# Six of every choice's eight heads move into the first 92 picks of the phase that gathers them

### What is the reference?

```python
def peer_ffn(h, w_q, sub_keys, expert_u, expert_v):
    q = (h @ w_q).reshape(bn, sn, PEER_HEADS, 2, PEER_DQ // 2)
    scores = jnp.einsum('bshpd,hpnd->bshpn', q, sub_keys)
    s, i = lax.top_k(scores, PEER_TOPK)                       # 16 of 128, two halves
    cand_s = s[..., 0, :, None] + s[..., 1, None, :]          # 256 candidates
    cand_i = i[..., 0, :, None] * N_KEYS + i[..., 1, None, :]
    top_s, pos = lax.top_k(cand_s, PEER_TOPK)
    idx, gate = take_along(cand_i, pos), softmax(top_s)
    a = gelu(einsum('tkd,td->tk', expert_u[idx], h)) * gate   # 128 picks a token
    return einsum('tk,tkd->td', a, expert_v[idx])

for l in range(2):
    x = x + g_m * mixer(l, modulated_norm(x))                 # attention
    x = x + g_f * peer_ffn(modulated_norm(x), ...)
return rms_norm(x, final_norm_g)
```

### Which lines change?

Every phase now starts with 92 picks beside which the last 50 of the 82 ticks of its own choice are spread. The picks 92 to 247 have the body for the next half (attention, output, norms) and the first 32 ticks of the next choice, which hold its heads 0 and 1. The first phase is handled in the same loop as the others, so VectorE adds rows there by the same rule (every second pick before attention, two of three from attention on). The costs given for a tick of a choice are made equal (16.0). The load of the sixth modulation row, once a part of its own, is issued behind the choice's weights.

```diff
-            if half:
-                parts.append(second_rows_part(nc, b, kit, 5, 6, ready))
...
-                    choice_part(nc, ins, b, kit, 1, half, s_chosen, 30.0)]
+                    choice_part(nc, ins, b, kit, 1, half, s_chosen, 16.0, rows=None if half else (5, 6, (s_y_added, 4)))]
...
-            phases = [layer0_parts(1) + [choice_part(nc, ins, b, kit, 0, 1, s_chosen, 26.0, rows=(0, 5))],
+            phases = [layer0_parts(1) + [choice_part(nc, ins, b, kit, 0, 1, s_chosen, 16.0, rows=(0, 5, None))],
...
+CHOOSING = 92
...
         chosen = FINE * (2 + FIRST_HEADS)
         plan.before(ticks_in(lead) + chosen)
-        plan.spread(choice.costs[chosen:], 0, PICKS - 2 * TOPK + 6)
-        (end,) = plan.spread(costs_of(phases[0]), PICKS - 2 * TOPK + 6, PHASE - LEAD, ticks_in(phases[0][:-1]))
-        halves, thirds = [], [(PICKS, end)]
-        for f in range(1, len(phases)):
-            first = f * PHASE + LAG + 4
-            attended = next((i for i, part in enumerate(phases[f]) if part.attends), 0)
-            middle, end = plan.spread(costs_of(phases[f]), first, (f + 1) * PHASE - LEAD, ticks_in(phases[f][:attended]),
-                                      ticks_in(phases[f][:-1]))
+        halves, thirds, rest = [], [], choice.costs[chosen:]
+        for f, phase in enumerate(phases):
+            first, until = f * PHASE + CHOOSING, (f + 1) * PHASE - LEAD
+            plan.spread(rest, f * PHASE, first)
+            body, following = (phase[:-1], phase[-1].costs) if f < len(phases) - 1 else (phase, [])
+            attended = next((i for i, part in enumerate(body) if part.attends), 0)
+            middle, end = plan.spread(costs_of(body) + following[:chosen], first, until, ticks_in(body[:attended]),
+                                      ticks_in(body))
+            rest = following[chosen:]
             if attended:
                 halves.append((first + ADD_LAG, middle))
                 thirds.append((middle, end))
```

More of the change, by code:

```diff
@@ L734, in product_part @@
     return Part(cost + [1], pe_program, reader("act"), reader("dve"), sp_program, early)
[L737 to L753, removed]
 def load_second_rows(sp, b, kit, first, last):
@@ L1233, in sp_program @@
             sp.wait_ge(s_chosen, heads0 + H - 1)
+            if rows[2] is not None:
+                sp.wait_ge(rows[2][0], rows[2][1])
             load_second_rows(sp, b, kit, rows[0], rows[1])
@@ L1888, in layer1_parts @@
                 ready = (s_y_added, 2 * (half + 1))
-                rows_ready = None if half else (kit.s_rows_in, 16 * kit.rows)
+                rows_ready = (kit.s_rows_in, 16 * kit.rows)
                 parts = [norm_part(nc, b, kit, half, b.mod[:, 0, :], b.mod[:, 1, :], ready, rows_ready),
                          projection_c_part(nc, ins, b, kit, half)]
-                if half:
-                    parts.append(second_rows_part(nc, b, kit, 5, 6, ready))
                 return parts + [
```

### Where does the old version spend its time?

The page is one execution under the profiler, slowest core; times in us unless marked ns, Lnnn a source line. Parts: engine busy times, 40 slices in busy tenths (PEclk is TensorE's granted clock), DMA queues, the critical chain, the costliest instruction groups (busy, mean ns, idle before and its releaser), DMA issues. The chain is left out here.

```text
span 3397.7 us, 29518 instructions
## 1 busy us (share of the span) xinstructions
PE 2739.1 (81%) x8452; PEld 1510.8 (44%) x8452; DVE 2349.1 (69%) x5509; ACT 1151.6 (34%) x3396; POOL 1165.7 (34%) x1085
## 2 busy tenths in 40 slices
PE   5797788799788779777889779885899777777776
PEld 4574544355555347443444347444444332222222
DVE  7775778767779955776788854886588954455444
ACT  1141233377423322632233322772233322322222
POOL 0110244322233333234444433343344443333332
PEclk9899899997899889778999989878999999999999
DMA  8782799987899899899999999899999999999997
GB/s 320 270 286 93 284 418 417 376 295 250 316 410 359 336 387 403 341 357 404 407 417 407 408 376 398 348 360 354 402 418 414 407 406 421 414 421 407 422 421 329
DMA packets 266716, 1247.27 MB, mean 367 GB/s; under 512 B 20117, under 2 KB 106533, under 8 KB 135351
## 3 DMA queue, kind: packets, MB, share of 16 engines
q0 software_dynamic: 156064, 1106.97, 81.2%
q1 hardware_dynamic: 110482, 138.36, 11.4%
q10 hardware_dynamic: 8, 0.06, 0.0%
HBM read 1243.18 MB, written 7.36 MB: 368 GB/s over the span
## 5 line engine op out<-in xcount | busy, mean ns | idle before, releaser
L1569 PE MATMUL psum<-space 128*128 128x512 f32 x3456 | 1715.3, 635 | 402.1 <-ACT space L1613 358.8
L1703 POOL DMA_INDIRECT space<-in_peer_uv,expert x1024 | 1133.0, 1106 | 1968.4 <-PE psum L1569 1420.8
L1644 DVE CUSTOM_DVE_ANT_0 space<-space,h 128x1024 f32<-128x1024 f32 x1024 | 1249.0, 1223 | 754.4 <-DMA space<-in_peer_uv,expert 717.0
L1569 PEld LDWEIGHTS psum<-space 128*128 128x128 f32 x3456 | 661.0, 200 | 1221.9 <-issue 599.8
L1602 ACT ACTIVATE space<-space 128x2 f32<-128x2 f32 x512 | 103.9, 203 | 1578.1 <-DVE space L1644 1576.7
L713 PE MATMUL psum<-space 128*128 128x256 f32 (+2 forms) x1584 | 375.3, 395 | 66.4 <-DMA space<-in_w_out_c 30.6
L713 PEld LDWEIGHTS psum<-space 128*128 128x128 f32 x1584 | 307.7, 197 | 148.0 <-issue 64.7
L1613 ACT ACTIVATE space<-ident,space 128x128 f32<-128x128 f32 x864 | 298.6, 387 | 3.2 <-PE psum L1569 2.2
L1248 PE MATMUL psum<-space 128*128 128x256 f32 x1024 | 264.9, 388 | 10.4 <-DVEq L574 7.9
L1248 PEld LDWEIGHTS psum<-space 128*128 128x128 f32 x1024 | 200.6, 196 | 138.1 <-issue 108.9
L1605 ACT ACTIVATE space<-space,gate 128x1 f32<-128x1 f32 x1024 | 245.6, 287 | 16.8
(11 more groups left out here) (181 smaller groups left out, 1817.9 us busy)
## 6 DMA issues: line engine op xcount, KB each, us to landing
space<-in_peer_w_q SPq DMA_DIRECT2D x32, 1024.0 KB
space<-in_ada_w SPq DMA_DIRECT2D x12, 2048.0 KB, 15.8
space<-in_ada_w POOLq DMA_DIRECT2D x24, 1024.0 KB, 5.6
space<-in_w_in_c SPq DMA_DIRECT2D x24, 1024.0 KB
space<-in_peer_uv,expert POOLq DMA_INDIRECT x1024
space<-in_w_out_ab SPq DMA_DIRECT2D x8, 1024.0 KB
space<-skewed SPq DMA_DIRECT2D x32, 256.0 KB
space<-in_w_out_c SPq DMA_DIRECT2D x8, 1024.0 KB
```

What stands on the lines that cost most here:

```text
L1569: last = nc.tensor.matmul(b.bank[part][:, :], b.diag2[:, n % DIAGS, :], b.pairs[:, p % PAIRS, 1, part * BANK:(part + 1) * BANK], start=(p ...
L1644: dve.tensor_tensor_reduce(out=row, in0=row, in1=b.h[:, tile(q), :], scale=1.0, scalar=0.0, op0=ALU.mult, op1=ALU.add, accum_out=b.dots2[: ...
L1703: pool.indirect_dma_start(out=b.pair_rows[q % PAIRS], out_offset=None, in_=ins["peer_uv"], in_offset=bass.IndirectOffsetOnAxis(ap=b.expert ...
```

### How fast was the old version?

| what | value |
|---|---|
| median of three runs | 3394.79 us (3391.5 to 3400.48) |
| the profiled execution's own time | 3399.53 us |
| its span in the trace | 3397.7 us |
| PE busy | 2739.1 us, 81% |
| DVE busy | 2349.1 us, 69% |
| ACT busy | 1151.6 us, 34% |
| HBM over the span | 368 GB/s |
| the indirect gathers' queue | 1106.97 MB, 81.2% of 16 engines |

### What was predicted before the run?

The prediction took transfers as every phase's floor (422 GB/s with gathers alone) and compute as the bound in the first phase's second part; 62 us there plus 10 us from the middle phases gave 3395 - 72 = 3323 us, range 3270 to 3375.

### What happened to the run time?

Change in run time: -1.6%.

The changed kernel takes 3336.47 us (median of 4 runs, 3329.26 to 3343.05) against 3393.4 us: ratio 0.9835, 95% interval 0.9807 to 0.9863, or about 56 us less (57 by the medians). The profiled execution took 3332.64 us with a span of 3330.7 us, 67.0 us less than the span before.

What follows compares the result with a forecast made beforehand.

Steps and rivals of the forecast that it cites:

- The first phase's term: First phase: six heads leave and attention gets more picks per tick, so about half of 128 us, 62 us, comes back.
- shortfall of 128 us: First phase, profile slices 8 to 15: against 420 GB/s they lack 1.50 slices of 84.9 us, about 128 us.
- The middle phases' term: Second and third phase: each gives six heads and takes six; better pacing brings 10 us.
- Nearly free in its new place: Start of the next phase: choice beside gathers should cost almost nothing, as it ran at 418 GB/s with fewer picks per head.
- six heads' weights: First and last phase: about 7 MB, costing some 16 us of transfers in the last and saving as much in the first.
- The ring: At three phase starts: might wait about 20 us each for six heads due just before the gathers that need them.
- The strongest way to slower: Three phase starts: ring waits about 20 us each, attention stays compute-bound, returns only 30 us; about 3425 us; slower 0.07.

### Why was the prediction right, and where its sum was not?

The forecast was 3323 us, with a range of 3270 to 3375, from 62 us back in the first phase and 10 us in the two middle ones, with nothing for the last. The kernel takes 3336.47 us, ratio 0.9835 (0.9807 to 0.9863). Between the two profiled executions the first phase gave back 70 us and the middle ones 7, and the last cost 10: 67 us, of which the medians show 57.

**The main cause.** The first phase carried fourteen heads of choice beside 256 picks, and there the transfer queue idled most: its second half ran at a DMA share of 0.89 and 334 GB/s for 448 us. With eight heads it runs at 0.97 and 376 GB/s for 386 us, and the phase ends 70 us earlier (1132 us and not 1202 us; 8 us of that come in its first half). It is also a condition that every later phase hands its own six heads on: with the first border alone moved, the first phase ended 67 us earlier, the second went from 761 to 832 us, and the total was 1.0003 of before.

**How the 70 us are made up.** The heads' engine work: leaving out the search and most of the projection of those six heads, in the old plan, made the kernel 29 us faster and the first phase 32 us shorter, where the choice runs (354 to 405 GB/s from 1000 to 1200 us). It left out the projection of six heads, though only that of four leaves the phase, so it is rather too much. Attention's pace: putting it back on 48 picks, with the heads still moved, cost 20 us of the gain and 31 us of the first phase, at 278 GB/s. Transfers: 5.0 MB fewer pass through this phase (the weights of two heads and the modulation rows); by 420 GB/s that is 12 us. The first two were run each by itself; the third is computed, and that the three add up (75 against 70) is argued, since no run had them together in one kernel.

**The first phase's term was right in kind and a little small:** 62 us forecast, 70 in the trace. The reasons given, VectorE saturated in the choice and attention on too few picks, are the two that the runs bear out. The size was in part luck: it was half of a shortfall of 128 us against 420 GB/s, and no row was behind the half.

**The middle phases' term is not settled.** It expected 10 us from better pacing, where slices of the profile fell short of 420 GB/s by 82 us. The two phases went from 761.3 and 776.0 to 759.6 and 770.6 us, 7 us in all, and a phase that an edit left alone differed by as much between two executions. Their DMA share was 0.98 and 0.97 before: the queue was busy, and its 393 and 387 GB/s were little room. With only the last border moved, TensorE was busy 77 us less in the third phase, which got 17 us shorter; the last phase then took 656 for 645 us.

The Trainium skill, "Perfetto Trace Analysis", section "Identifying the Most-Contended Engine", advises to judge DMA by HBM utilization rather than by occupancy, as 16 engines make occupancy misleading. In this kernel it was the other way round. Against the 420 GB/s of gathers alone, the 387 GB/s of the third phase suggested 61 us of room, the share of 0.97 only 23 us; with the last border alone moved that phase became 17 us shorter (the kernel 0.9982 of before).

**"Nearly free in its new place" holds only with a condition.** The forecast took it from a later choice that ran at 418 GB/s. A phase with eight heads does run at the transfers' pace, but one with fourteen does not: that is the 832 us of the second phase above. In the last phase, whose VectorE had been busy half the time (321 of 647 us), the work was nearly free: the phase took 645 to 649 us in four kernels without the six heads and 654 to 656 us in four with them.

**The weights were mis-sized.** The forecast let six heads' weights, about 7 MB and 16 us, pass from the first phase to the last. The loads run ahead of the search, and the trace shows only two heads' weights, 2.36 MB or 5.6 us by 420 GB/s, behind each border. The forecast let the two cancel and put the last phase at nothing. The saving in the first phase is part of its 70 us, and the last grew by 8 us on the mean of these eight kernels (10 us between the two profiled ones), so the sum lacks that term.

**The ring did not wait for heads at the phase starts.** The strongest way to slower gave 20 us at each of three. GpSimd's waits for expert numbers rose from 104.6 to 105.5 us in all, with one new wait of 1.7 us.

**Two side changes show no gain of their own.** With VectorE's added rows in the first phase put back to the old window (47 of the 63 rows that it had gained) the kernel took 3331.49 us, ratio 0.9827 (0.9808 to 0.9847). With the even costs alone, and no head moved, it took 3413.72 us, ratio 1.0064: pacing helped only once work had left. The third side change, the sixth modulation row loaded behind the choice's weights, was not run by itself.

The Trainium skill, "DMA: Bandwidth & Descriptors", section "Issuing engines are not separate DMA queues", says that transfers issued by any engine share the same 16 DMA engines and interleave. The trace agrees: the weights are issued by SyncE and the gathers by GpSimd, and in the changed kernel's last phase the stretch from 2700 to 2750 us, with a head's weights loaded beside the gathers, moved 421 GB/s, no more than gathers alone (422).

### What carries over to other kernels?

Before moving work between stages that all run beside one transfer stream, write down the queue's busy share of each stage: idle share times length is a first guess at what relief can bring, and no bound. Here 0.11 of 448 us is 49 us, and that half of the phase became 62 us shorter, with 12 us of transfers gone; 0.03 of 776 us is 23 us, and 17 us came. The shortfall against 420 GB/s says 92 and 61 us: GB/s below the peak at a nearly full share is little room. A shift to the next stage pays only if that stage can pass on as much, down to one whose engines are idle; with the first border alone moved, nothing was gained. Look also at which parts of the work really move: what is loaded ahead stays behind. And a stage's parts should get their turns by what they cost: attention squeezed into 48 picks starved the ring, and the lighter picks behind it gave back only a part.

### What was not expected of the hardware?

TensorE's granted clock fell where its work was thinned out, and the time did not rise with that. In the third phase with six heads taken away the mean was 0.82 in place of 0.91, with TensorE busy 565 in place of 642 us, and the phase was 17 us shorter; of the two levels, 2.4 and 1.2 GHz, it must have stood more often at the lower. In the first phase's second half of the changed kernel it was 0.84. With TensorE adding more of the rows there it was 0.92, with 344.55 in place of 314.41 us of busy time, and the stretch took the same time, 389.5 us against 385.8 us:

```profile
735.00:1125.00 390.00, 344.55 (x1201) 195.47 (x1200) 279.27 (x620) 212.50 (x489) 152.39 (x130) 0.92 0.96 374
```
